# Gate projection GA moved to the front of a decoder layer, with its shift row added later

## The edit

The product of GA's 2048 columns is made first, from x normalised and scaled but without shift1, as soon as the scale is known; scale1 is made in four quarters of 512 columns, then shift1 in four quarters, each from eight loads of two row tiles. The 32 GA units come between them, and their result goes to DRAM. What the missing shift would have added, shift1 @ w_in of those columns, is summed by VectorE from a second load of the same weights (two runs of 1024 columns, in place of two runs of `w_ada`), turned into a row by a product with a diagonal matrix, and added in the merge, which has 20 units a block instead of 28. x is normalised by rows before it is transposed, instead of through a sum over partitions after it. GpSimd no longer makes the low parts of the first 16 units; VectorE does. gate2's two runs move from the merge and the out projection into the down projection. In the diff, lines of "..." stand for what is left out.

```diff
-MERGE_UNITS = 8 + 8 + 4 + 8
...
+MERGE_UNITS = 8 + 4 + 8
...
-MOD_TILE = (0, 16, 8, 24, 48, 56, 64, 72, 32, 40, 80, 88)
...
+EARLY = 8
...
+MOD_TILE = (None, None, 48, 56, 32, 40, 64, 72, 80, 88)
...
+GATE2_FIRST = 12
...
+def gate2_tile(d):
+    if GATE2_FIRST <= d < GATE2_FIRST + KT:
+        return d - GATE2_FIRST
+    if GATE2_FIRST + KT < d <= GATE2_FIRST + 2 * KT:
+        return d - GATE2_FIRST - 1
...
+            def load_early(n):
+                quarter, part = n // 8, n % 8
+                col = D + quarter * NB if quarter < 4 else (quarter - 4) * NB
+                if n >= EARLY:
+                    sp.wait_ge(col_done, 2 * (n - EARLY + 1))
+                sp.dma_start(early[:, part], ada_k[:, 2 * part:2 * part + 2, col:col + NB]).then_inc(early_full[part], 16)
...
+            def load_first(n):
+                if n < U_GA3:
+                    k, col = n // 3, C_GA + n % 3 * NB
+                elif n < U_QKV:
+                    k, col = n - U_GA3, C_GA + 3 * NB
+                else:
+                    k, col = (n - U_QKV) // 3, (C_AKV, C_AQ, C_AQ + NB)[(n - U_QKV) % 3]
+                load(Run(0), n, w_in_u[k][:, :, col:col + NB])
...
-            for k in range(4):
-                load_half(0, 0, k)
-            a = Run(0)
-            for n in range(4 * KT):
-                col = MOD_TILE[n // KT] * P
-                load_ada(a, n, n % KT, slice(col, col + ADA_W))
-                if n in (30, 32, 34, 36):
-                    load_half(0, 1, (n - 30) // 2)
-                if n in (44, 46, 48, 50):
-                    load_half(0, 2, (n - 44) // 2)
-            for k in range(4):
...
+            for n in range(8):
+                load_early(n)
+            for n in range(3):
+                load_first(n)
...
+            for n in range(5):
+                load_early(32 + n)
+                load_first(21 + n)
+            for n in range(5, 8):
...
+            two_by_two(U_GQK, w_in_u, C_GQ, 0, in_k, C_GA)
+            two_by_two(U_GV, w_in_u, C_GV, 1, in_k, C_GA + ADA_W)
+            two_by_two(U_GR, w_in_u, C_GR, 2, ada_k, MOD_TILE[2] * P)
...
-            for k in range(16):
-                pool.wait_ge(hi_done, k + 1)
-                pool.tensor_tensor(w_lo[:, k % SLOTS], stage[:, k % SLOTS], w_hi[:, k % SLOTS].bitcast(F32), ALU.subtract).then_inc(lo_done, 1)
...
+                    f = act.activation(h_hi[:, kt], xnT[:, kt], ACT.Copy, scale=a1[:, kt:kt + 1])
...
+            def columns(n):
+                quarter, part = n // 8, n % 8
+                dve.wait_ge(early_full[part], 16 * (quarter + 1))
+                for r in range(2):
+                    kt = 2 * part + r
+                    to = colacc[:, quarter % 2]
+                    if n or r:
+                        dve.wait_ge(col_done, 2 * n + r)
+                    if kt == 0:
+                        TS(to, early[:, part, r], cact[:, 0:1], None, ALU.mult).then_inc(col_done, 1)
+                    else:
+                        STT(out=to, in0=early[:, part, r], scalar=cact[:, kt:kt + 1], in1=to, op0=ALU.mult, op1=ALU.add).then_inc(col_done, 1)
+            def take_scale(q):
+                tiles = slice(4 * q, 4 * q + 4)
+                dve.wait_ge(col_sum, q + 1)
+                own(TT(a1[:, tiles], b4[:, 0:4], V_G1[:, tiles], ALU.mult))
+                TT(a1[:, tiles], a1[:, tiles], b1[:, tiles], ALU.add).then_inc(col_taken, 1)
...
+            def xa_lo(pair):
+                dve.wait_ge(xahi_done, pair + 1)
+                dve.wait_ge(col_taken, pair // 2 + 1)
+                for kt in (2 * pair, 2 * pair + 1):
+                    f = STT(out=h_lo[:, kt], in0=xnT[:, kt], scalar=a1[:, kt:kt + 1], in1=h_hi[:, kt].bitcast(F32), op0=ALU.mult, op1=ALU.subtract)
+                f.then_inc(xa_ready, 1)
+            def h_of(pair):
+                dve.wait_ge(col_taken, 4 + pair // 2 + 1)
+                if pair >= 2:
+                    dve.wait_ge(h_ready, pair - 1)
                 for j in range(2):
                     kt = 2 * pair + j
-                    f = STT(out=x_lo[:, kt], in0=xn(kt), scalar=shift(kt), in1=x_hi[:, kt].bitcast(F32), op0=ALU.add, op1=ALU.subtract)
-                f.then_inc(ready, 1)
+                    f = TS(hr[:, kt % 4], xnT[:, kt], a1[:, kt:kt + 1], mod[:, kt:kt + 1], ALU.mult, ALU.add)
+                f.then_inc(hr_done, 1)
+                dve.wait_ge(hr_done, pair + 1)
+                dve.wait_ge(hhi_done, pair + 1)
+                for j in range(2):
...
+                for j in range(NT):
+                    f = TS(diag[:, j * P:(j + 1) * P], ident[:], ga_col[:, NT * i + j:NT * i + j + 1], None, ALU.mult)
+                f.then_inc(diag_ready, 1)
+                for k in range(AHEAD, 8 + AHEAD):
+                    lo(Run(first), k)
+                    times_c(a, k - 4, k - 4, first=k == 4)
+                    if i and k == AHEAD + 3:
+                        merged_lo(i - 1)
+                    if k == AHEAD + 4:
+                        dve.wait_ge(ga_row, i + 1)
+                        dve.wait_ge(ga_in, 16 * (i + 1))
+                        TT(sig_a[:], sig_a[:], b4.unsqueeze(1).broadcast_to([P, 2, NB]), ALU.add).then_inc(ga_added, 1)
...
+            for d in range(8 + AHEAD, 4 * DOWN_UNITS):
+                lo(Run(U_DOWN), d)
+                n = gate2_tile(d)
+                if n is not None:
+                    times_c(Run(KT * E_GATE2), n, n % KT, acc_dn, n % KT == 0, ada_dn)
+                if d == 28:
+                    dve.wait_ge(gate2_in, 16)
+                    take_gate(E_GATE2, gate2, 0, (psum[:, 0], psum[:, 1]))
...
+            def first_unit(n):
+                if n < U_GA3:
+                    k, b = n // 3, n % 3
+                    token_unit(Run(n - k), k, (b56_tok, ps_tok[:, 0], ps_tok[:, 1])[b], h_hi, h_lo, k == 7)
+                else:
+                    token_unit(Run(U_GA3), n - U_GA3, b56_tok, h_hi, h_lo, n == U_QKV - 1)
+            pe.wait_ge(xnT_ready, 5)
+            reduce_early(0)
+            for n in range(U_GA3):
+                if n % 3 == 0:
+                    pe.wait_ge(xa_ready, n // 3 + 1)
+                first_unit(n)
+                if n in (4, 10, 16):
+                    reduce_early(n // 6 + 1)
+                if n == 22:
+                    reduce_early(4)
...
+            for n in range(24):
+                if n % 3 == 0:
+                    pe.wait_ge(h_ready, n // 3 + 1)
+                if n < 3:
+                    pe.wait_ge(ga_out, n + 2)
+                second_unit(n)
...
+                for b, (units, xh, xl) in enumerate(((8, h_hi, h_lo), (4, ya_hi, ya_lo), (8, yg_hi, yg_lo))):
+                    n = 3 * i + b
+                    par = (1 + n) % 2
+                    free(par, 7 + (n + 1) // 2)
+                    if b == 2:
                         pe.wait_ge(yg_ready, 4)
                     for k in range(units):
-                        token_unit(u, k, ps_tok[:, par], xh, xl, k == units - 1)
-                        if i and b == 0 and k == 1:
-                            merged_back(i - 1)
+                        token_unit(Run(first), k, ps_tok[:, par], xh, xl, k == units - 1)
+                        if b == 0 and k == 1:
+                            if i:
+                                merged_back(i - 1)
...
+                    if b == 1 and k == 3:
+                        pe.wait_ge(ps_free[0], 27)
+                        spread_mod(E_GATE2, acc_dn, (psum[:, 0], psum[:, 1]))
+                    if b == 2 and k == 3:
+                        spread_mod(E_GATE2 + 1, acc_dn, (psum[:, 2], psum[:, 3]))
```

More of the change, by code:

```diff
@@ L37 @@
 ADA_COLS = ADA_W // P
[L41 to L44, removed]
-MERGE_UNITS = 8 + 8 + 4 + 8
+U_GA3 = 24
+U_QKV = 32
+U_GQK = 56
+U_GV = 88
+U_GR = 120
+U_MERGE = 152
+MERGE_UNITS = 8 + 4 + 8
 U_WOUT = U_MERGE + 4 * MERGE_UNITS
@@ L351, in _ @@
[L351 to L371, removed]
@@ new lines, in _ @@
+            sp.dma_start(vrows[0:96, 0, :], rows(b_ada[0], P)).then_inc(c_in, 16)
+            sp.dma_start(vrows[96:112, 0, :], rows(g1[0], P)).then_inc(c_in, 16)
+            for t in range(2):
+                sp.dma_start(x_tok[:, t], x_t[:, t]).then_inc(x_in[t], 16)
+            for n in range(8):
+                load_early(n)
+            for n in range(3):
+                load_first(n)
+            for q in range(1, 4):
+                load_early(8 * q)
+                load_first(6 * q - 3)
+                load_early(8 * q + 1)
+                load_first(6 * q - 2)
+                load_early(8 * q + 2)
+                load_first(6 * q - 1)
+                load_early(8 * q + 3)
+                load_early(8 * q + 4)
+                load_first(6 * q)
+                load_early(8 * q + 5)
+                load_first(6 * q + 1)
+                load_early(8 * q + 6)
+                load_early(8 * q + 7)
+                load_first(6 * q + 2)
+                if q == 1:
```

(331 more changed lines are left out.)

434 lines of the change are left out of this document (171 added, 263 removed).

## The computation

```python
mod = silu(c) @ w_ada + b_ada                      # one row of 6 * 2048
shift1, scale1, gate1, shift2, scale2, gate2 = jnp.split(mod, 6, axis=-1)
h = rms_norm(x, norm1_gain) * (1 + scale1) + shift1
proj = h @ w_in
aq, ak, av, gq, gk, gv, gr, glr, ga, gb = jnp.split(proj, offsets, axis=-1)
y_attn = sliding_window_attention(aq, ak, av, ...)
y_gla = gated_linear_attention(gq, gk, gv, ..., gr, ...)
merged = sigmoid(ga) * (y_attn @ w_branch_attn) + sigmoid(gb) * (y_gla @ w_branch_gla)
x = x + gate1 * (merged @ w_out)
h2 = rms_norm(x, norm2_gain) * (1 + scale2) + shift2
x = x + gate2 * conv_ffn(h2, w_ffn_up, ..., w_ffn_down)
```

## Where the time went without the edit

| what | value |
|---|---|
| median of three runs | 1731.73 us |
| the profiled execution, its own time | 1728.59 us |
| its span | 1726.9 us |
| PE busy | 1607.0 us (93%) |
| DVE busy | 1165.2 us (67%) |
| ACT busy | 792.7 us (46%) |
| HBM over the span | 226 GB/s, 386.35 MB read |
| chain that ended last | PE 86%, DVE 6%, DMA 5% |

### One profiled run, no edit

The page is one execution under the profiler, slowest core; times in us unless marked ns, Lnnn a source line. Parts: engine busy times, 40 slices in busy tenths (PEclk is TensorE's granted clock), DMA queues, the critical chain, the costliest instruction groups (busy, mean ns, idle before and its releaser), DMA issues.

```text
span 1726.9 us, 23736 instructions
## 1 busy us (share of the span) xinstructions
PE 1607.0 (93%) x8877; PEld 1395.9 (81%) x8877; DVE 1165.2 (67%) x1205; ACT 792.7 (46%) x932; POOL 78.6 (5%) x52
## 2 busy tenths in 40 slices
PE   4184999999999999999979799999999999999999
PEld 3184999887899888888868688888888888888887
DVE  5797356588786776867758666767666666654553
ACT  3022533476676534344324455555555555433332
POOL 3052000000122000000000000000000000000000
PEclk8586989999999999999989899999999999999999
DMA  8988758566666788888888456666666666666663
GB/s 265 336 267 246 239 172 279 181 228 218 209 220 226 280 328 279 294 304 293 291 302 295 134 153 189 191 187 191 185 193 187 190 191 187 192 197 205 204 205 117
DMA packets 180449, 390.72 MB, mean 226 GB/s; under 512 B 14050, under 2 KB 18702, under 8 KB 179614
## 3 DMA queue, kind: packets, MB, share of 16 engines
q1 hardware_dynamic: 180382, 389.82, 69.3%
HBM read 386.35 MB, written 3.15 MB: 226 GB/s over the span
## 4 chain that ended last, share of the span: by engine, by line
PE 86%; DVE 6%; DMA 5%; ACT 1%; issue 1%; SPq 0%; DVEq 0%; ACTq 0%
PE ps L1179 85%; DMA ada<-in_w_ada 3%; DVE acc L784 3%; DMA stage<-in_w_out 1%; DVE acc_odd L784 1%; DVE h_lo L807 1%; PE ps L1280 0%; DVE xn L832 0%; DMA vrows<-in_ffn_conv_w 0%; DMA stage<-in_w_in 0%; ACT w_hi L533 0%; PE ps L1509 0%; DVE w_lo L773 0%; PE ps L1372 0%; DVE xr L1102 0%
## 5 line engine op out<-in xcount | busy, mean ns | idle before, releaser
L773 DVE TENSOR_TENSOR w_lo<-stage,w_hi 128x1024 fp32r<-128x1024 f32 x512 | 628.5, 1230 | 442.5 <-ACT w_hi L533 441.4
L533 ACT ACTIVATE w_hi<-stage 128x1024 fp32r<-128x1024 f32 x528 | 556.7, 1058 | 763.2 <-PE ps L1179 665.9
L1179 PE MATMUL ps<-h,w_hi 128*128 128x512 f32 x1408 | 490.2, 395 | 0.0
L1179 PE MATMUL ps<-h,w_lo 128*128 128x256 f32 x1408 | 390.9, 278 | 0.0
L1179 PEld LDWEIGHTS ps<-h,w_hi 128*128 128x128 f32 x1408 | 265.0, 188 | 61.6
L1179 PEld LDWEIGHTS ps<-h,w_lo 128*128 128x128 f32 x1408 | 265.4, 188 | 0.0
L1179 PE MATMUL ps<-h_hi,w_hi 128*128 128x256 f32 x672 | 197.3, 294 | 16.3 <-DVE h_lo L807 10.9
L784 DVE SCALAR_TENSOR_TENSOR acc<-ada,cact,acc 128x1024 f32<-128x1024 f32 x136 | 195.4, 1437 | 7.1 <-DMA ada<-in_w_ada 3.2
L1179 PE MATMUL ps<-h_lo,w_hi 128*128 128x256 f32 x672 | 193.1, 287 | 0.0
L1179 PE MATMUL ps<-h_hi,w_lo 128*128 128x256 f32 x672 | 193.1, 287 | 0.0
L1179 PE MATMUL ps<-w_hi,h_hi 128*128 128x512 f32 (+1 forms) x416 | 163.3, 392 | 0.0
(11 more groups left out here) (234 smaller groups left out, 1751.3 us busy)
## 6 DMA issues: line engine op xcount, KB each, us to landing
stage<-in_w_in SPq DMA_DIRECT2D x184, 512.0 KB, 4.1
ada<-in_w_ada SPq DMA_DIRECT2D x176, 512.0 KB, 5.0
stage<-in_w_ffn_up SPq DMA_DIRECT2D x176, 512.0 KB, 3.6
stage<-in_w_ffn_down SPq DMA_DIRECT2D x88, 512.0 KB, 4.5
stage<-in_w_branch_gla SPq DMA_DIRECT2D x32, 512.0 KB, 5.1
stage<-in_w_out SPq DMA_DIRECT2D x32, 512.0 KB, 6.0
stage<-in_w_branch_attn SPq DMA_DIRECT2D x16, 512.0 KB, 6.3
ada_out<-in_w_ada SPq DMA_DIRECT2D x16, 512.0 KB, 6.5
```

Source lines behind the costliest of these rows:

```text
L533: act.activation(w_hi[:, u.slot(k)], stage[:, u.slot(k)], ACT.Copy).then_inc(hi_done, 1)
L773: TT(w_lo[:, u.slot(k)], stage[:, u.slot(k)], w_hi[:, u.slot(k)].bitcast(F32), ALU.subtract).then_inc(lo_done, 1)
L1179: return pe.matmul(out, lhsT, rhs, start=start, stop=stop, skip_group_check=True)
```

## On the chip

New time over old: 0.9876, so faster.

The changed kernel takes 1711.35 us (four runs, 1710.46 to 1713.20) against 1734.33 us (four runs, 1730.15 to 1740.41): a ratio of 0.9876, 95% interval [0.9838, 0.9914]. It is faster by 1.2% (23 us), less than half of what was forecast (50 us, to 1682 us, range 1660 to 1708). The profiled execution took 1710.46 us.

What follows compares the result with a forecast made beforehand. TensorE was taken to bound the kernel from about 165 us on, after waiting for the modulation; 89 - 23 (front) - 12 (merge) - 6 (down projection) + 2 (out projection) = 50 us, giving 1682 us, 1660 to 1708 in 8 cases of 10.

Steps and rivals of the forecast that it cites:

- TensorE bounds the kernel from 165 us on, and 32 units taken out of the merge are worth 89 us less a loss to loads: Merge: 32 units at 2.79 us fill TensorE's early wait instead, worth 89 us, less 3 us a block, 12 in all.
- The front (all that stands ahead of GQK), costed as the longest of three separate sums: Ahead of GQK: loads 190 to 201 us, VectorE 175 us and gaps, then TensorE's remaining units; 23 us given back.
- VectorE's sums at 64 x 1.28 = 82 us: Ahead of GQK: VectorE's column sums, 64 at 1.28 us, part of its 175 us of work there.
- At 203 us some 12 units would be left: Ahead of GQK: after the last shift quarters, near 195 us, TensorE has some 12 units left, 33 us.
- About 15 us for the small products (16 columns) and head sums before GQK: Just before GQK: small products with wgl follow the remaining units, about 15 us, so GQK starts near 243 us.
- The low clock as the strongest way to a slower kernel: Ahead of GQK: clock stays 0.50, 44 units at 5.6 us, kernel about 1769 us; slower by over 1% given 0.04.
- 6 us lost in the down projection: Down projection: 32 units and 32 gate2 loads at once, 33.5 MB in 89 us; about 6 us lost.
- 2 us back in the out projection: Out projection: it loses less at its start, 2 us back.
- Nothing for the up projection: Up projection: no change in its time was forecast, 0 us.

## Afterwards

### Why the prediction of 1682 us was wrong

The main cause: the stage up to GQK, the first projection behind Q, K and V, grew by 54.3 us (220.0 to 274.3) where 23 were allowed, and 20 us of that are TensorE standing in its program ahead of the sums over partitions (the products with ones that turn VectorE's column sums into scale1 and shift1), with the slow products behind these waits. With seven of these sums moved behind units that were ready, and nothing else touched, that stage ended 20 us earlier and the kernel took 1687.5 instead of 1711.4 us. About 17 to 21 of these 24 us come from the edit: the up projection of either kernel runs 9 us quicker or slower from one execution to the next, and at equal pace the kernels took 1680.3 against 1700.9 us, or 1693.8 against 1710.5 us.

- **TensorE bounds the kernel from 165 us on, and 32 units taken out of the merge are worth 89 us less a loss to loads.** The path was right, the loss was not. In the kernel before, the page's slices of 43 us have TensorE at 4 tenths up to 173 us and at 9 from there (the fifth slice) on. The merge went from 307.4 to 224.5 us, -82.9 where 89 less 12 was forecast. No loss to loads shows: TensorE was busy 224.44 of 224.50 us with loads at 328 GB/s, and its products of 512 columns started 0.227 us apart before and after. A unit's twelve products are thus 2.72 us, and 32 units 87 us; the forecast's 2.79 us held a share of the block's sums and transposes, which stay. The other 4 us are what was added to the four blocks, the products with the diagonal matrix and the slower starts behind them.
- **The front (all that stands ahead of GQK), costed as the longest of three separate sums (loads 190 to 201 us, VectorE 175 us and gaps, TensorE's remaining 12 units).** The step that failed. The last column sum ended at 203 us, near the forecast 195, but no engine was full from 24 us until then: TensorE waited 37.9 us for sums, VectorE 20.1 us for a free buffer, and the loads ran at a share of 0.88. Each engine works in order, and the sum over partitions is in TensorE's order ahead of ready units. TensorE idled 3 to 8 us, its clock was then 0.5 (products of 512 columns 0.43 instead of 0.23 us apart), the unit behind the sum freed its buffer late, VectorE stalled 2 to 4 us, and so the next sums were late too: the seven turns from one sum to the next, from 25 to 203 us, took 24 to 26 us each. With the sums later, the first four still took 24 to 25 us with the loads at 339 GB/s, a share of 0.97, and the last three 22 to 24 us. The Trainium skill, page "PSUM — Partial Sum Buffer", section "Engine vs sequencer instructions", says that matmuls start and complete in program order; the trace agrees, with 4.74 us of idle time ahead of a sum and a ready unit behind it.
- **VectorE's sums at 64 x 1.28 = 82 us.** They took 93.9 us: the change makes them as 128 sums of 512 columns at 0.75 us where the forecast took 64 of 1024 columns at 1.28 us. VectorE was busy 159 of the first 203 us, so this term did not set the end alone, but it leaves less room than was thought.
- **At 203 us some 12 units would be left.** There were 16, because TensorE stood ahead of the last shift sum with 40 of 56 units done. At 2.88 us for a unit in that layout, slower at first behind the wait, they and the sum took the 50 us to 252.7 us, not 33. With the sums later 13 were left, and took 43 us.
- **About 15 us for the small products (16 columns) and head sums before GQK.** They took 21.6 us at a granted clock of 0.58. In the kernel with later sums they still took 20.2 us. Between its start of GQK at 254 us and the forecast 243 us these are 5 us too many and the units behind the last sum 10, while that sum came 4.5 us early.
- **The low clock as the strongest way to a slower kernel (44 units at 5.6 us, 1769 us).** As an all or nothing it did not come: the clock was 0.83 over the front from 24 to 203 us, low behind the waits and full in between. But it was a real part of the cost. With small idle products in the waits, the order unchanged, the clock was 0.94 and the front 13 us shorter. The Trainium skill, page "TensorE: Matmul & The Clock Gate", section "HAM oscillation — how this bites in real kernels", describes a loop whose every turn starts cold because of the wait before it; the trace agrees: behind each of the eight waits for a sum the products started at about half the pace, 0.43 instead of 0.23 us apart for 512 columns and 0.21 instead of 0.12 us for 256.
- **What the place of a sum is worth.** With only the three sums of the scale quarters put one unit later, the front gained 1 us where 8 to 11 were expected. The wait only moved behind the sum, since the next unit needs its result. The other 19 us came when the four shift sums, with three ready units each, were put later as well.
- **6 us lost in the down projection, 2 us back in the out projection.** They were 3.5 and 3.5 us. The loss in the down projection is not one to loads either: TensorE never waited there at 357 GB/s, and its products with the weights kept 0.227 us. It is the eight products of gate2's sums, 2.6 us, and the slower starts behind them, which the change moved there.
- **Nothing for the up projection.** It took 499.1 us in the profiled execution and 489.7 us in a second one of the same program; 9 us of the shortfall were the execution's, not the change's. The sum then closes: 31.3 us of front, 9.2 of up projection and 1.1 of the three projections from GQK on, less 5.9 (merge), 2.5 and 1.5 us gained on the forecast, are 31.7 us; the span gained 18.3 and 50 were forecast.

Not settled: what holds the other 34 us of the front's growth with the sums moved, of which 23 were forecast. From 24 to 203 us its loads then ran at 318 GB/s, a share of 0.92, and VectorE was busy 157.77 of 178.70 us, so both are near their limit, but neither was lightened by itself.

### What to carry to other kernels

The time of a stage in which several in-order engines feed each other through a few buffers is not the longest of their sums of work: go through one turn of it, and ask of every wait what ready work stands behind it in the same program. A reduction whose input comes late belongs behind the units that are ready without it. Where the very next unit needs its result, as with the scale sums here, moving it back gains nothing (1 us); where three ready units stood behind it, it paid. Where a wait can't be hidden, its price on TensorE includes the slow products behind it, and these hold buffers that other engines need.

### What the runs showed of the hardware

The up projection of one and the same program ran at two paces, 489.7 and 499.1 us, with the granted clock printed as 1.00 in both: a product of 512 columns took 0.230 or 0.237 us on average, one of 256 columns 0.117 us in both. It was seen in two kernels in both directions, so single traces of this kernel can differ by 9 us where nothing was changed; what decides the pace stays open. Added work made a kernel faster: 112 idle products (16 ahead of each of seven sums) shortened the front by 13 us. And the clock fell without any idle time: in the changed kernel the products of 16 columns ahead of GQK started 0.11 us apart up to 256 us and 0.21 us apart from there on, although TensorE was busy 21.60 of 21.60 us.
